# Load order of biases, w_up and w_down, places of the second transposes, and banks of two early halves in a hybrid attention and ConvFFN layer

## The diff under test

GpSimd issues the biases of pairs 2 and 3 ahead of the w_up blocks of the same step. One w_down block follows each whole w_up group from group 9 on, where before one followed each finished group or late sample part from group 5 on (four are loaded earlier in both). The second norm and transposes of the prompts' rows, and `m2P`, move to later steps of the attention. The ten early up halves get other PSUM banks: half 2 moves from 6 to 4, half 3 from 7 to 6, half 4 from 0 to 7.

```diff
@@ -177,11 +177,11 @@
         6: [("qb", 2)], 7: [("qb", 3)], 8: [("cm", 8)], 9: [("qbO", 0)], 10: [("qbO", 1)], 11: [("cm", 9)],
         12: [("qbO", 2)], 13: [("qbO", 3)], 14: [("vaW", 4)], 15: [("vaW", 5)], 16: [("vbW",), ("vx",)],
         17: [("wo", 0, 0), ("yg", 0, 0)], 18: [("ys", 0, 0), ("wo", 0, 1)], 19: [("ys", 0, 1), ("yg", 0, 1)], 21: [("ya", 0), ("vaW", 2), ("cm", 6)],
-        23: [("nl", 10), ("nx", 10)], 24: [("t2", 0), ("cm", 7)], 25: [("wo", 1, 0), ("yg", 1, 0)], 26: [("ys", 1, 0), ("wo", 1, 1)],
-        27: [("ys", 1, 1), ("yg", 1, 1)], 29: [("ya", 1), ("vaW", 3)], 31: [("gt", 11), ("nl", 11), ("nx", 11)], 32: [("t2", 1)],
-        33: [("wo", 2, 0), ("yg", 2, 0)], 34: [("ys", 2, 0), ("wo", 2, 1)], 35: [("ys", 2, 1), ("yg", 2, 1)],
-        38: [("ya", 2), ("wo", 3, 0), ("yg", 3, 0)], 39: [("ys", 3, 0), ("wo", 3, 1)], 40: [("ys", 3, 1), ("yg", 3, 1), ("nl", 12), ("nx", 12)],
-        42: [("t2", 2)], 43: [("ya", 3), ("gt", 10)], 45: [("nl", 13), ("nx", 13)], 46: [("t2", 3)], 47: [("m2P",)],
+        24: [("nl", 10), ("cm", 7)], 25: [("wo", 1, 0), ("yg", 1, 0)], 26: [("nx", 10), ("ys", 1, 0), ("wo", 1, 1)],
+        27: [("ys", 1, 1), ("yg", 1, 1)], 29: [("ya", 1), ("vaW", 3), ("t2", 0)], 31: [("gt", 11), ("nl", 11)], 32: [("nx", 11)],
+        33: [("wo", 2, 0), ("yg", 2, 0)], 34: [("ys", 2, 0), ("wo", 2, 1)], 35: [("ys", 2, 1), ("yg", 2, 1)], 36: [("t2", 1)],
+        38: [("ya", 2), ("wo", 3, 0), ("yg", 3, 0)], 39: [("ys", 3, 0), ("wo", 3, 1)], 40: [("ys", 3, 1), ("yg", 3, 1)], 41: [("nl", 12), ("nx", 12)],
+        43: [("ya", 3), ("t2", 2), ("gt", 10)], 45: [("nl", 13)], 46: [("nx", 13)], 48: [("t2", 3)], 50: [("m2P",)],
         53: [("uP", 0), ("mi", 0), ("tq", 0), ("uP", 1)]})
     s += [("mi", 1), ("tq", 1), ("uP", 2), ("mi", 2), ("tq", 2), ("uP", 3), ("mi", 3), ("tq", 3), ("wh",), ("wo", 4, 0), ("yg", 4, 0), ("ys", 4, 0)]
     s += [("wo", 4, 1), ("ys", 4, 1), ("yg", 4, 1), ("h1",), ("wo", 5, 0), ("yg", 5, 0), ("ys", 5, 0), ("wo", 5, 1), ("ya", 4), ("ys", 5, 1)]
@@ -203,7 +203,7 @@
     return k % 3 if k < 2 * LEAD else (k - 2 * LEAD + 1) % 4
 
 
-UP_BANK = [6, 7, 6, 7, 0, 6, 4, 1, 5, 2]
+UP_BANK = [6, 7, 4, 6, 7, 6, 4, 1, 5, 2]
 SPLIT = (7,)
 DOWN_PP = [up_pair(40 + d % 4) for d in range(6)]
 
@@ -1318,16 +1318,16 @@
                     load_hb(1)
                 if n == NUP + 2:
                     pool.wait_ge(pe_pj, LAST_PROJ)
-                if n >= NUP + 2:
-                    for _ in range(min(3, 10 - nwu)):
-                        load_up(nwu)
-                        nwu += 1
                 if n == NUP + 3:
                     pool.wait_ge(pe_cm, ("gt", 11))
                     load_hb(2)
                 if n == NUP + 4:
                     pool.wait_ge(pe_qk, NUP + UNITS_O.index((0, "u3")))
                     load_hb(3)
+                if n >= NUP + 2:
+                    for _ in range(min(3, 10 - nwu)):
+                        load_up(nwu)
+                        nwu += 1
             elif st == ("wo", 5, 1):
                 pool.wait_ge(pe_wo, (5, 1))
                 for g in range(10, NWU):
@@ -1370,7 +1370,7 @@
                 if k != "uP" and g + NWU < NPAIR:
                     pool.wait_ge(pe_up, st)
                     load_up(g + NWU)
-                if k != "uP" and nwd < 11:
+                if k == "uC" and g >= 9 and nwd < 11:
                     load_down(nwd)
                     nwd += 1
```

## What the kernel has to compute

```python
def adaln(cond, w_mod, b_mod):
    m = (jax.nn.silu(cond) @ w_mod + b_mod)[:, None, :]
    return jnp.split(m, 6, axis=-1)

def neighborhood_attn(q, k, v, ck, cv, rpb):
...
    bias = rpb[:, drow[:, None, :, None], dcol[None, :, None, :]]
...
    s_nb = jnp.einsum('brqhd,brkhd->bhrqk', qg, kg).astype(jnp.float32) * scale + bias[None]
    s_nb = jnp.where(valid[None, None, None], s_nb, NEG_INF)
...

def conv_ffn(h, w_up, conv_w, conv_b, w_down):
    u = h @ w_up
    up = jnp.pad(u, ((0, 0), (1, 1), (0, 0)))
    u = up[:, :-2] * conv_w[0] + up[:, 1:-1] * conv_w[1] + up[:, 2:] * conv_w[2] + conv_b
    gate, val = jnp.split(u, 2, axis=-1)
    return (jax.nn.silu(gate) * val) @ w_down

# for the prompts, and in the same way for the samples with their own attention:
    sh1, sc1, gt1, sh2, sc2, gt2 = adaln(c_ctx[None], w_mod[l], b_mod[l])
    h = modulate(rmsnorm(xp, g_mix_pre[l]), sh1, sc1)
...
    xp = xp + gt1 * rmsnorm(merge_heads(oa, ob, g_grp_a[l], g_grp_b[l], w_out[l]), g_mix_post[l])
    h = modulate(rmsnorm(xp, g_ffn_pre[l]), sh2, sc2)
    xp = xp + gt2 * rmsnorm(conv_ffn(h, w_up[l], conv_w[l], conv_b[l], w_down[l]), g_ffn_post[l])
```

## The kernel as it stood

| core 7 | busy us | share of the span |
|---|---|---|
| PE (TensorE matmul) | 347.7 | 81% |
| DVE (VectorE) | 211.4 | 49% |
| ACT (ScalarE) | 190.5 | 45% |
| POOL (GpSimd) | 115.9 | 27% |

### One profiled run, no edit

One profiled execution on the slowest core, in us unless ns is written; L12 is line 12 of the kernel. 1 busy time (PEld: TensorE's weight loads), 2 busy tenths in 40 slices (PEclk: granted clock), 3 DMA queues, 4 the chain that ended last, 5 costly groups with the idle time before them and its releaser, 6 DMA issues.

```text
span 427.8 us, 7613 instructions; the slowest of 8 cores (419.0 to 427.8 us)
## 1 busy us (share of the span) xinstructions
PE 347.7 (81%) x2698; PEld 188.3 (44%) x2698; DVE 211.4 (49%) x365; ACT 190.5 (45%) x356; POOL 115.9 (27%) x152
## 2 busy tenths in 40 slices
PE   0122698499998987797667999899996999999995
PEld 0121264246554544443323446566563555444442
DVE  1212225632356444515635487988773777323322
ACT  5320025523688654555644367755552555232111
POOL 8200032100357411223100035785432233200000
PEclk9999999879999998989959899999996999999999
DMA  7999999997899987499960069599997000011121
GB/s 170 191 176 160 156 211 253 175 218 274 135 191 182 170 157 136 72 160 164 168 107 0 2 129 197 97 162 160 164 171 156 0 2 0 2 49 49 51 76 73
DMA packets 19685, 55.25 MB, mean 129 GB/s; under 512 B 1824, under 2 KB 8384, under 8 KB 17728
## 3 DMA queue, kind: packets, MB, share of 16 engines
q0 software_dynamic: 13840, 43.11, 60.9%
q1 hardware_dynamic: 5808, 11.65, 8.5%
HBM read 88.94 MB, written 5.78 MB: 221 GB/s over the span
## 4 chain that ended last, share of the span: by engine, by line
PE 56%; DMA 21%; ACT 7%; DVE 6%; issue 6%; POOL 3%; ACTq 0%; DVEq 0%; POOLq 0%
PE pp L543 14%; PE pp L740 12%; DMA wka<-w_a 10%; PE pp L721 9%; DMA wu<-w_up 7%; PE pp L727 6%; PE pp L787 5%; DMA HB<-nabias 4%; PE pp L718 3%; PE pp L535 1%; ACT PT L957 1%; PE pp L704 1%; PE pp L678 1%; PE pp L592 1%; DVE OTnP L1188 1%
## 5 line engine op out<-in xcount | busy, mean ns | idle before, releaser
L721 PE MATMUL pp<-h2T,wu 128*128 128x512 bf16 x272 | 66.2, 388 | 3.3 <-DMA wu<-w_up 3.3
L957 ACT ACTIVATE PT<-pp 128x516 bf16<-128x516 f32 (+5 forms) x52 | 41.6, 811 | 32.1 <-PE pp L662 21.7
L918 ACT ACTIVATE ta<-pp,cst_s 128x772 f32<-128x772 f32 x34 | 33.8, 994 | 46.5 <-PE pp L727 46.5
L727 PE MATMUL pp<-h2T,wu 128*128 128x260 bf16 (+1 forms) x352 | 45.6, 277 | 1.6 <-DVE taO L1084 1.6
L740 PE MATMUL pp<-wd,aTb 128*128 128x512 bf16 x204 | 46.2, 379 | 0.9 <-POOL aTb L1369 0.9
L1369 POOL TENSOR_TENSOR aTb<-ta,ta 128x772 bf16<-128x772 f32 x17 | 31.0, 1822 | 55.3 <-DVE ta L1084 42.4
L1081 DVE SCALAR_TENSOR_TENSOR ta<-pp,cst_s,ta 128x771 f32<-128x771 f32 x34 | 34.7, 1019 | 20.2 <-ACT ta L918 20.2
L727 PEld LDWEIGHTS pp<-h2T,wu 128*128 128x128 bf16 x352 | 34.5, 98 | 14.5 <-issue 2.5
L721 PEld LDWEIGHTS pp<-h2T,wu 128*128 128x128 bf16 x272 | 26.9, 99 | 30.0 <-issue 5.7
L1313 POOL TENSOR_TENSOR sq<-OT 128x256 bf16<-128x256 f32 (+1 forms) x24 | 18.3, 764 | 76.9 <-DVE OT L1173 76.0
L535 PE MATMUL pp<-identb,xn 128*128 128x128 bf16 x96 | 9.3, 255 | 36.4 <-DVE xn L1036 36.4
(11 more groups left out here) (210 smaller groups left out, 594.9 us busy)
## 6 DMA issues: line engine op xcount, KB each, us to landing
wm<-w_mod POOLq DMA_DIRECT2D x12, 1024.0 KB, 21.3
wu<-w_up POOLq DMA_DIRECT2D x22, 512.0 KB, 13.9
wd<-w_down POOLq DMA_DIRECT2D x11, 512.0 KB, 20.6
HB<-nabias POOLq DMA_DIRECT2D x4, 580.5 KB, 15.0
xP<-xp SPq DMA_DIRECT2D x4, 512.0 KB, 11.7
xws<-xw POOLq DMA_DIRECT2D x4, 512.0 KB, 62.0
wo<-w_out POOLq DMA_DIRECT2D x1, 2048.0 KB, 30.8
Gbc<-gsc SPq DMA_DIRECT2D x2, 1024.0 KB, 17.1
```

The costliest lines, as they stand in the source:

```text
L721: pe.e.matmul(ps[b], lhsT=w[:, kc, gv, :], rhs=h2T[:, kc, 0:512], start=(kc == 0), stop=(kc == 7))
L727: ins = pe.e.matmul(dst, lhsT=w[:, kc, gv, :], rhs=h2T[:, kc, lo:NH2], start=(kc == 0), stop=(kc == 7))
L918: act.e.activation(out=t_, in_=pu, func=AF.Identity, bias=cbT[:, ch:ch + 1], scale=cwT[:, ch, 1:2]).then_inc(act_ffn.h, act_ffn.tick(("mid ...
L957: act.e.activation(out=PT[u % 4][:, :, 0:width], in_=src, func=AF.Exp).then_inc(act_attn.h, act_attn.tick(("exp", u)))
```

## A guess before measuring

TensorE was taken to bound the kernel, idle where the change acts. Core 7 loses 3.9 + 2 + 3.3 + 3 + 5 + 2.5 - 1, about 18 us; core 2 ends near 415, so 428.94 goes to about 416 us (409 to 424.5).

## On the chip

Run time went down by 4.8%.

The changed kernel takes 408.34 us (median of 4 runs, 407.8 to 409.74), against 429.65 us (median of 4) of the kernel before: 0.9523 of it, with a 95% interval of 0.9476 to 0.957, or some 21 us less. The profiled execution took 409.74 us; its cores span 404.0 to 408.7 us, where those of before spanned 419.0 to 427.8 us.

The account below looks back on a forecast made before the run.

Parts of the forecast that it names:

- The terms for core 7: Slowest core's gains: 3.9 + 2 + 3.3 + 3 + 5 + 2.5 - 1, about 18 us.
- The w_down blocks make a w_up block late: Group 15's w_up block, 30.09 us to land, comes in time: 3.3 us wait and about 3 us slow restart go.
- Waits for taps in banks 6 and 7: Early up halves: in other banks uP 2 and uP 3 stop waiting for taps just begun, 2.5 of 3.0 us.
- The biases: Last pair's biases, issued ahead of w_up, land in about 9 us: 3.9 us wait goes, plus 2 us clock.
- The transposes: Second transposes at pair ends find xn rows ready: 5 of 8.2 us gained, part coming back as other waits.
- Cores 1 and 2 gain some 12 us, and core 2 sets the new end near 415 us: Cores without a w_up wait gain some 12 us; core 2, at 426.8 us, ends last, near 415 us.
- The modulation of the prompts' rows may hold the first w_up product by up to 1 us: End of attention: modulation starts later and may delay the first w_up product, a loss of up to 1 us.
- The other side: Later transposes and modulation hold first w_up products, w_down crowds last blocks, idle only moves, clock falls again: 431 us.

## Review

### Why the prediction was right in its direction, and too small

Main cause: attention gets to the first w_up product sooner. Counted from the first w_out product of the prompts, ahead of all that the change touches, it comes 12.0 us earlier on core 7 and 10.9 us in the mean of cores 0 to 3, of gains in span of 20.7 and 18.9 us. In that mean 5.8 us of it is idle time of TensorE that is gone, and 5.1 us is the same products run faster, at a granted clock of 0.97 instead of 0.89. It takes both the later places of the second norms and transposes and the earlier biases. The rest is 4.4 us in the early halves and 5.1 us in the whole groups on core 7.

The prediction was 416 us, between 409 and 424.5; the kernel takes 408.34 us, just below that range. The terms for core 7 add up to 18.7 us (it said about 18), and core 7 gained 20.7 us. Two sizes were too small: slow clock behind TensorE's waits in attention, taken as 2 us where the products on core 7 ran 4.2 us faster (61.9 to 57.7 us busy), and the gain of the cores without a wait for w_up, taken as some 12 us where cores 1 and 2 gained 20.2 and 20.8 us. Step by step:

**The w_down blocks make a w_up block late**, and TensorE restarts slowly behind the wait. Right where it could be tested. The forecast gave 3.3 us for the wait and 3 for the slow restart. On core 7 the whole groups became 5.1 us shorter. With the w_down loads alone put back, a w_up block took 28 to 31 us to land again on cores 0 to 3, TensorE waited 2.4 to 4.3 us for it, and the whole groups took 4.8 us more in their mean. The time of that kernel, 414.93 us, is no measure of this: it is set by cores 4 to 7, which had no such wait and ran at a lower clock, as they did with the changed w_down loads on the same chip. What the loads cost those cores stays open.

**Waits for taps in banks 6 and 7.** In the early halves of the w_up product two products waited for VectorE's taps to free their PSUM banks. Right, sized at 2.5 us. With the banks alone put back both waits returned, 3.0 us, and the stretch from the first w_up product to the first whole group was 2.7 to 2.9 us longer on the three cores with a steady clock. On core 7 before it held slow products as well: the eight behind the second wait took 3.16 us, where eight at full clock take 1.73 to 1.90. That is why the stretch became 4.4 us shorter there.

**The biases.** Issued ahead of the w_up blocks they are in time, as forecast: they land in 9.4 to 12.3 us on core 7 (the forecast was about 9), and the wait is gone. What each part is worth alone can't be read off its term, though. The prediction took 3.9 us of wait and 2 us of slow clock for the biases, and 5 us for the transposes, and the two don't act apart:

| first w_up product, mean of cores 0 to 3 | places before | places after |
|---|---|---|
| biases behind w_up | 224.9 us | 220.7 us |
| biases ahead of w_up | 224.2 us | 213.4 us |

Biases ahead with the places of before were worth 0.7 us, the new places with late biases 4.2 us, both together 11.5 us. Counted from the first w_out product of the prompts, the three are 0.5, 3.4 and 10.9 us. (The four cells are single profiled executions, and the two with one part each also have the new banks and w_down order, which act later than this point. Four executions that share both parts reach it at 212.3 to 213.7 us in this mean, so 0.7 us is no more than their spread.) With the places of before, the modulation of the prompts' rows stood on VectorE ahead of OT, the operation that frees the banks of the next attention outputs. In the kernel before this lay in the shadow of the bias wait; once the biases came in time it was in the open, as a wait of TensorE of 2.24 us on core 1. With the modulation alone moved late in that kernel, the product began 2.6 us earlier. With late biases TensorE came to them earlier and waited longer, up to 7.4 us instead of 3.7 on core 2. So each part hid the other's gain. For both together the terms may be added: 3.9 + 2 + 5, less 1 for the modulation, is 9.9 us, against 12.0 measured on core 7, so this is not what made the forecast too small.

**The transposes: 5 of 8.2 us, with no slow clock.** The idle time was right and the clock was missed. The waits for xn, the rows of the second norm that the transposes read, fell to 1.7 us on core 7, but 2.6 us came back as waits of `cm` products (of the modulation) for VectorE and 0.5 us as waits for PT, which ScalarE writes, so about 3.4 us were gained there. With the biases, TensorE's idle time from the first w_out product of the prompts to the first w_up product fell from 17.6 to 9.8 us on core 7, 7.8 us, where the idle terms made 3.9 + 5 - 1 = 7.9. The prediction priced slow clock behind the biases (2 us) and behind w_up, and put that behind the waits for xn at nothing. The busy time of this stretch fell by 4.2 us on core 7, by 7.5 us on core 1, whose clock went from 0.87 to 1.00, and by 1.5 us on core 2. Two such waits on core 2 before: behind 2.38 us for xn the eight transposes took 0.96 us instead of 0.61; behind a later one of 1.89 us they took 0.61 us, but seven w_out products that started 1.5 us later took 2.95 us, where eight at full clock take 1.90. The Trainium skill, in "TensorE: Matmul & The Clock Gate", section "What's actually happening", says that a gate lets through part of the clock's pulses by how busy TensorE has been lately. The traces agree, with the same eight products at 3.57 us behind a wait and at 1.73 us in a busy stretch; the dips of the next paragraph, at a TensorE that was 9.9 of 10 us busy, are another matter.

**Cores 1 and 2 gain some 12 us, and core 2 sets the new end near 415 us.** This is the step that missed by most: they gained 20.2 and 20.8 us. Of core 2's 20.8 us, 3.2 us lie ahead of all that the change touches (its first w_out product began at 148.0 us before and 144.8 us after) and are luck of two executions. From there to the first w_up product it gained 9.6 us, where the terms made 9.7 (3.7 + 2 + 5 - 1), in the early halves 4.6 instead of 2.5, and in the whole groups 3.6 instead of nothing. In that last stretch core 2 had waited only 0.3 us for w_up before, but its granted clock was 0.88 from 280 to 290 and from 300 to 310 us. The traces don't show that the change ended this. In the execution before all of cores 0 to 3 have it (0.88 to 0.91 in such windows, products of up to 438 ns) and cores 4 to 7 show 1.00 from 280 to 310 us; in the execution after cores 4 to 7 have it between 250 and 280 us (0.89 to 0.93) and cores 0 to 3 don't; and a later execution of the changed kernel has it on no core. So it goes with the four cores of one die and with the execution, and what lowers the clock there stays open.

**The modulation of the prompts' rows may hold the first w_up product by up to 1 us.** It didn't: on core 1 it ran on VectorE from 209.77 to 212.46 us, ahead of the first product at 212.72, which shows no wait.

**The other side**, idle time only moved and w_down crowding the last blocks, did not come: the eleven w_down blocks landed in a median of 7.9 us on core 7, against 20.6 before, and no wait for w_up or w_down was left.

### What to carry to other kernels

Waits that end at the same point of the program hide each other: before adding their sizes, ask what stands next in each engine's program once the longest is gone, and here it was a long VectorE stage ahead of the one that frees a bank. Price each idle gap of TensorE with the slow products behind it as well. In a queue that is kept full, place a load by when its data are first used: with the loads of w_down, used last, put back alone, the median time to landing of the w_up blocks on core 1 rose from 8.7 to 14.5 us. And before a gain of a few microseconds is given to a change, look at a point ahead of all that it touches: here core 2 was 3.2 us ahead there already.

### What the runs showed of the hardware that I had not expected

Gaps of about the same length need not cost the same. In the kernel before, core 7 waited 3.3 us for w_up and core 4 2.6 us, and the next eight products took 3.57 us on both, at the lower clock (1.2 GHz). With the w_down loads put back core 3 waited 3.3 us for w_up as well, and its next eight took 1.89 us, at full clock (2.4 GHz).

Granted clocks between the two levels in a window, such as 0.88, also came in a stretch in which TensorE was 9.9 of 10 us busy, on all four cores of a die at once: core 2 before, 300 to 310 us, where cores 0, 1 and 3 show 0.91, 0.91 and 0.88, and cores 4 to 7 show 1.00.

```profile
300.00:310.00 10.00, 9.91 (x57) 5.77 (x57) 7.13 (x9) 3.95 (x5) 5.45 (x5) 0.88 1.04 169
```
